# A hybrid decoder step on eight cores: another order in the first input projections, and 13 normed blocks turned by DMA

### Which function is being tuned?

```python
h = rmsnorm(x, norm_mix)
proj = h @ w_in                       # 1024 -> u | gb | gc | v, 512 each
d, new_pool = multi_scale_pool(u)     # trailing means over 2/4/8/16, minus the token
a = einsum('btgc,gcd->btgd', d, w_pool) * pool_scale
conv, new_conv = causal_dwconv(gc * v, conv_w)      # 3 taps
x = x + concat([a, gb * conv]) @ w_out
h = rmsnorm(x, norm_ffn)
up = h @ w_up                         # 1024 -> 2 * 2816
upc, new_ffn = causal_dwconv(up, ffn_conv_w) + ffn_conv_b
val, gate = split(upc)
x = x + (silu(gate) * val) @ w_down
y = rmsnorm(x, norm_final)
```

### Which lines change?

Several things move in the first pass, and 13 blocks are turned in another way.

- The scaled blocks of tile 3's first norm (4) and the first three blocks of the second norm of tiles 1, 2 and 3 (9) are turned by a DMA transpose from `hbuf`, issued by SyncE; VectorE then multiplies the gain in, in place (`weigh`). `hbuf` has four buffers instead of three. The windows issue these turns and the `weigh` in a new order (`s2_tail`, `n1_two`).
- In the first pass: the taps of a short convolution are issued a pair later (`late`), the adds of one pooling sum earlier than its mean, two pairs' small products go to a `G` bank instead of a `TR` bank, the first tap and the history of the small convolution go from VectorE to ScalarE, the four `fold` come behind the first three pairs of tile 1, and there are more filler matmuls at the start.
- The third weight load is issued ahead of the state loads, two input blocks wait for another weight, and two of the six late loads of `w_down` move behind the 15th and the 19th weight load.

```diff
-        hbuf = [sb(f"hbuf{i}", [128, D], BF16) for i in range(3)]
+        hbuf = [sb(f"hbuf{i}", [128, D], BF16) for i in range(4)]
...
-                 reads=[("W", i // 2)], writes=keys, dsem=f"D_xt1_{i}")
+                 reads=[("W", (0, 0, 2, 2)[i])], writes=keys, dsem=f"D_xt1_{i}")
...
-        RES_AFTER = {4: (0, 1), 5: (2, 3), 7: (4,)}
+        RES_AFTER = {4: (0, 1), 5: (2, 3), 7: (4,), 14: (13,), 18: (14,)}
         TMP0 = NW + 7
-        LATE = list(range(9, 15))
+        LATE = [9, 10, 11, 12]
         TMP_RES = {TMP0 + i: 5 + i for i in range(4)}
-        W_AFTER = {0: [("x1", 0)], 1: [("x1", 2)], 2: [("W", 1)], 3: [("xrot", 1)], 4: [("wdown", 6)]}
+        W_AFTER = {0: [("x1", 0)], 1: [("x1", 2)], 2: [("W", 1)], 3: [("xrot", 1)], 4: [("wdown", 5)]}
...
+            def turn_dma():
+                P.op("sp", lambda e: e.dma_start_transpose(out=dstT[:, :, col0:col0 + 128], in_=hb[:, :]), reads=[hk],
+                     writes=dstkeys, dsem=f"D_turn{HKI[hk]}")
+
+            def weigh():
+                dst = dstT[:, :, col0:col0 + 128]
+                P.op("dve", lambda e: e.tensor_tensor(
+                    out=dst, in0=dst, in1=cst_sb[:, gcol:gcol + 8].unsqueeze(2).to_broadcast([128, 8, 128]), op=ALU.mult),
+                    reads=["cst"], writes=dstkeys)
+                hfree.append(HKI[hk])
+            if dma:
+                return Steps(scale, turn_dma, weigh)
+
...
+            return norm_transpose(src, 128, sk, hb, hk, dst, i * 128, C_G1, keys(i), power, act_scale, dma=(s >= 3))
...
-        U_AT = ({3: (2.5, 1, 4), 2: (4, 2, 5), 1: (5, 4, 8), 0: (7, 7, 8)}, {3: (1,), 2: (2,), 1: (4,), 0: (8,)},
+        U_AT = ({3: (2.5, 1, 4), 2: (3, 2, 5), 1: (5, 4, 8), 0: (7, 7, 8)}, {3: (1,), 2: (2,), 1: (4,), 0: (8,)},
...
-            def smalls(self, slot):
-                i = trctr[0] % 2
-                trctr[0] += 1
+            def smalls(self, slot, main=False):
+                if main:
+                    g = galloc(2)
+                    h = SmallBank(G[g], gk(g), gt(g), lambda: gdone(g))
+                else:
+                    i = trctr[0] % 2
+                    trctr[0] += 1
+                    h = SmallBank(TRF[i], ("TR", i), ("TRt", i), lambda: None)
                 for half in range(2):
-                    mm_feat(slot, half, hTs, ["hTs"], NSM, TRF[i][:, half * NSM:(half + 1) * NSM], ("TR", i))
-                return i
+                    mm_feat(slot, half, hTs, ["hTs"], NSM, subT(h, half), h.key)
+                return h
 
             def pair(self, slot, free):
...
-                gsm = self.smalls(slot) if small else None
+                gsm = self.smalls(slot, pi in (2, 3)) if small else None
                 for half, (kind, j) in enumerate(pair):
                     self.slots[(kind, j)] = (gg[half], gsm, half)
+                if self.mid is not None:
+                    self.mid()
+                    self.mid = None
                 if free:
                     release(slot)
+                self.run_late()
                 for half, (kind, j) in sorted(enumerate(pair), key=lambda t: POST_RANK[t[1][0], "v" in (pair[0][0], pair[1][0])]):
...
+                        early = s == 0 and j == 3
+                        self.hold.append((0 if early else at[0], fin_u[0]))
+                        self.hold.append((at[0], fin_u[1]))
...
-                        rest = small_cv(j, gsm, half) if small else None
-                        main_cv(s, j, g, bs)
-                        if rest is not None:
-                            rest()
+                        late_s = small_cv(j, gsm, half) if small else (lambda: None)
+                        late_m = main_cv(s, j, g, bs)
+                        self.late += [late_s, late_m]
...
+                if s != 1:
+                    self.run_late()
+
+            def run_late(self):
+                while self.late:
+                    self.late.pop(0)()
...
+            return norm_transpose(x1[r], 128, [("x1", r)], hb, hk, aT, i * 128, C_G2, [("aT", k, i) for k in range(8)],
+                                  act_scale=(s == 0), dma=(s >= 1 and i < 3))
...
+        def s2_tail(s, n2):
+            for i in range(len(n2), 4):
+                n2.append(s2_block(s + 1, i))
+                if i >= 1 and n2[i - 1].fns:
+                    n2[i - 1].step()
+                    n2[i - 1].step()
+            gab = (galloc(), galloc())
+            s4_mm(3, ALLK[0:8], True, False, gab)
+            n2[3].step()
+            for i in (0, 1):
+                n2[i]()
+            s4_mm(3, ALLK[8:16], False, False, gab)
+            n2[3].step()
+            n2[2].step()
+            s4_mm(3, ALLK[16:NFF], False, True, gab)
+            return lambda: s4_post(s, 3, gab)()
+
...
+            def n1_two(i):
+                if nx2 is None:
+                    return
+                for n in (i, i + 1):
+                    pb.append(norm1_block(nx2, n))
+                for n in (i, i + 1):
+                    pb[n].step()
+                for n in (i, i + 1):
+                    pb[n].step()
+
+            def n1_weigh(i):
+                for p in pb[i:i + 2]:
+                    p.step()
+            n1_two(0)
             if nx2 is not None:
-                pb[0].step()
-                pb[1].step()
...
+                s4_block(s, i)()()
                 load_x1(s + 1, i + 1)
-            if s == 0:
-                s4_small()()
-                free_slots.extend(range(NW, NW + 7))
-                pump()
-            n2 = []
-            for i in range(4):
-                n2.append(s2_block(s + 1, i))
-                if i == 0:
-                    pb.pop(0)()
-                if i >= 1:
-                    n2[i - 1].step()
-                if i >= 2:
-                    n2[i - 2].step()
-            gab = (galloc(), galloc())
-            s4_mm(3, ALLK[0:8], True, False, gab)
-            n2[3].step()
-            n2[2].step()
-            s4_mm(3, ALLK[8:16], False, False, gab)
-            n2[3].step()
-            s4_mm(3, ALLK[16:NFF], False, True, gab)
-            return lambda: s4_post(s, 3, gab)()
+                if i == 1:
+                    n1_weigh(0)
+                    n1_two(2)
+            n1_weigh(2)
+            return s2_tail(s, [])
...
+        pump(3)
...
-        keep_busy(8)
+        keep_busy(24)
         nb.append(norm1_block(0, 2))
         nb[2].step()
         nb[1].step()
+        keep_busy(10)
         nb[2].step()
         nb.append(norm1_block(0, 3))
         nb[3].step()
+        keep_busy(16)
         S, T = Stage1(0), Stage1(1)
         ws = [next_weights()]
         S.cols(0, ws[0], 0, 256)
@@ -1312,12 +1348,13 @@
         nbs = norm_transpose(xs_sb[0:NSM, :], NSM, ["xs"], hs, "hs", hTs, 0, C_G1, ["hTs"])
         nbs.step()
         ws.append(next_weights())
+        nbs.step()
         S.cols(1, ws[1], 0, 512)
-        nbs.step()
         S.pair(ws[0], False)
         nt = [norm1_block(1, i) for i in range(2)]
         nt[0].step()
         nt[1].step()
+        S.flush(2.5)
         S.pair(ws[1], False)
 
         def S_main(pi):
@@ -1332,38 +1369,43 @@
         def T_pair():
             T.pair(ws[T.pi], True)
         S_main(2)
+        nt += [norm1_block(1, i, act_scale=True) for i in range(2, 4)]
         nt[0].step()
+        nt[2].step()
         nt[1].step()
-        nt += [norm1_block(1, i, act_scale=True) for i in range(2, 4)]
-        nt[2].step()
         nt[3].step()
         S_main(3)
         S_pair()
         nt[2].step()
-        nt[3].step()
-        S.flush(2.5)
+        S.mid = nt[3].step
+        S_pair()
         scale_wpool()
-        S_pair()
         S_pair()
         for i in range(3):
             T_pair()
-            fold(i)
             if i == 0:
                 load_res(9)
                 load_res(10)
             S_pair()
+            T.run_late()
+        fold(3)
         S.flush(8)
+        fold(2)
         sample_state_outputs_s1()
         load_states_s3()
         load_x1(1, 0)
         T_pair()
-        fold(3)
+        fold(1)
+        T.run_late()
         T_pair()
+        fold(0)
         n2 = [s2_block(0, 0)]
         T_pair()
+        T.run_late()
         n2.append(s2_block(0, 1))
         n2[0].step()
         T_pair()
+        T.run_late()
         n2[0].step()
         n2.append(s2_block(0, 2))
         n2[1].step()
```

More of the change, by code:

```diff
@@ L524, in __call__, with norm_transpose @@
                     self.step()
-        def norm_transpose(src, nrows, srckeys, hb, hk, dstT, col0, gcol, dstkeys, power=False, act_scale=False):
+        def norm_transpose(src, nrows, srckeys, hb, hk, dstT, col0, gcol, dstkeys, power=False, act_scale=False, dma=False):
             hbv = hb[0:nrows, :]
@@ L567, in v3 @@
             return ap.rearrange("p (a b) -> p a b", b=b)
-        hfree = [0, 1, 2]
-        HKI = {("hb", i): i for i in range(3)}
+        hfree = [0, 1, 2, 3]
+        HKI = {("hb", i): i for i in range(4)}
```

(121 more changed lines are left out.)

1 line of the change is left out of this document (removed).

### What did one profiled run look like?

One profiled execution on the slowest core, in us unless ns is written; L12 is line 12 of the kernel. 1 busy time (PEld: TensorE's weight loads), 2 busy tenths in 40 slices (PEclk: granted clock), 3 DMA queues, 4 the chain that ended last, 5 costly groups with the idle time before them and its releaser, 6 DMA issues.

```text
span 726.4 us, 12730 instructions; the slowest of 8 cores (720.1 to 726.4 us)
## 1 busy us (share of the span) xinstructions
PE 689.3 (95%) x3788; PEld 334.7 (46%) x3788; DVE 492.2 (68%) x846; ACT 347.0 (48%) x809; POOL 215.5 (30%) x414
## 2 busy tenths in 40 slices
PE   5869799889999999999999999999999999999996
PEld 4534345445554454444444444444444444444442
DVE  4277767578886245788878566877777276888724
ACT  4344342567775112877643233766621234666521
POOL 2242100467774000455431000444420001443300
PEclk8989899989999999999999999999999999999999
DMA  8998593887787456999989430999987212980002
GB/s 198 234 170 125 97 214 62 131 146 132 126 137 152 67 164 166 172 189 187 184 150 164 145 117 1 177 166 163 155 144 123 105 71 54 162 135 1 4 29 88
DMA packets 26742, 94.62 MB, mean 130 GB/s; under 512 B 3358, under 2 KB 3742, under 8 KB 26674
## 3 DMA queue, kind: packets, MB, share of 16 engines
q0 software_dynamic: 18288, 66.59, 56.5%
q1 hardware_dynamic: 8242, 26.95, 11.1%
q10 hardware_dynamic: 144, 0.26, 0.1%
HBM read 150.36 MB, written 10.01 MB: 221 GB/s over the span
## 4 chain that ended last, share of the span: by engine, by line
PE 82%; DMA 7%; DVE 5%; issue 2%; ACT 2%; DVEq 0%; SPq 0%; ACTq 0%; POOL 0%; POOLq 0%
PE G L598 53%; PE G L905 12%; PE G L906 12%; DMA wslot<-w_str 3%; DMA yp<-x1b 3%; PE TR L598 2%; PE TR L554 2%; PE G L1142 1%; DMA x1b<-xp 1%; DVE w_down_sb L769 1%; DVE arena L769 1%; ACT hbuf L496 0%; DVE arena L830 0%; DVE arena L842 0%; DVE actT L558 0%
## 5 line engine op out<-in xcount | busy, mean ns | idle before, releaser
L969 ACT ACTIVATE arena<-G,cst_sb 128x512 f32<-128x512 f32 x176 | 135.4, 776 | 86.2 <-PE G L598 85.1
L598 PE MATMUL G<-aT,wslot 128*128 128x512 bf16 x736 | 165.8, 383 | 1.3 <-DVE arena L1007 1.0
L998 DVE SCALAR_TENSOR_TENSOR arena<-G,cst_sb,arena 128x512 f32<-128x512 f32 x176 | 124.0, 747 | 43.7 <-ACT Esave L974 41.0
L598 PE MATMUL G<-aT,sm_arena 128*128 128x512 bf16 x672 | 146.8, 379 | 0.0
L1007 DVE SCALAR_TENSOR_TENSOR arena<-G,cst_sb,arena 128x512 f32<-128x512 f32 x176 | 125.5, 744 | 4.9 <-DVE OFp L1005 0.5
L905 PE MATMUL G<-w_down_sb,actT 128*128 128x512 bf16 x330 | 125.1, 379 | 0.0
L906 PE MATMUL G<-w_down_sb,actT 128*128 128x512 bf16 x330 | 125.1, 379 | 0.0
L978 POOL TENSOR_TENSOR actT<-arena 128x512 bf16<-128x512 f32 x88 | 95.5, 1086 | 72.9 <-ACT arena L976 60.9
L598 PEld LDWEIGHTS G<-aT,wslot 128*128 128x128 bf16 x736 | 71.3, 99 | 85.3 <-issue 4.9
L598 PEld LDWEIGHTS G<-aT,sm_arena 128*128 128x128 bf16 x672 | 65.7, 98 | 78.6
L496 ACT ACTIVATE hbuf<-x1b 128x1024 bf16<-128x1024 f32 x29 | 30.7, 1057 | 136.5 <-DVE x1b L868 110.8
(11 more groups left out here) (167 smaller groups left out, 775.2 us busy)
## 6 DMA issues: line engine op xcount, KB each, us to landing
wslot<-w_str POOLq DMA_DIRECT2D x58, 512.0 KB, 7.3
sm_arena<-w_str POOLq DMA_DIRECT2D x50, 512.0 KB, 7.4
x1b<-xp SPq DMA_DIRECT2D x13, 512.0 KB, 5.0
yp<-x1b SPq DMA_DIRECT2D x12, 512.0 KB, 3.9
w_down_sb<-w_down POOLq DMA_DIRECT2D x11, 512.0 KB, 10.3
xrot<-xp SPq DMA_DIRECT2D x10, 512.0 KB, 6.3
w_down_sb<-w_str POOLq DMA_DIRECT2D x4, 512.0 KB, 18.9
w_out_sb<-w_out POOLq DMA_DIRECT2D x4, 512.0 KB, 15.0
```

The costliest lines, as they stand in the source:

```text
L598: ins = e.matmul(out_ap, lhsT=wslot[slot][:, k, half * 128:(half + 1) * 128], rhs=rhsT[:, k, c0:c0 + ncols], start=(k == 0), stop=(k == nk ...
L969: P.op("act", lambda e, tp=tp, g=g, c=c, h=h: e.activation(out=tp[:, h, 2:514], in_=G[g][:, :], func=AF.Identity, scale=cc(C_FW + 3 * c), ...
L998: P.op("dve", lambda e, g=g, c=c, h=h: e.scalar_tensor_tensor(out=tp[:, h, 1:513], in0=G[g][:, :], scalar=cc(C_FW + 3 * c + 1), in1=tp[:, ...
```

### How fast was the old version?

| | before |
|---|---|
| median of 3 runs | 730.68 us (727.58 to 747.07) |
| profiled execution | 728.0 us |
| span of its slowest core (3) | 726.4 us |
| PE busy | 689.3 us (95%) |
| DVE / ACT / POOL busy | 492.2 / 347.0 / 215.5 us |
| DMA moved | 94.62 MB, mean 130 GB/s |
| mean granted TensorE clock, core 3 | 0.978 |
| chain that ended last, share of the span | PE 82%, DMA 7%, DVE 5%, issue 2%, ACT 2% |

### What was expected?

TensorE was taken to bound the kernel from about 150 us on, with gaps before. Turns 5.9, gaps 6 and clock 1, less 2 for moved waits, gave about 11 us off 729 to 730: 718.5 us, 8 in 10 between 709 and 728.

### What happened to the run time?

The edit saved 1.7% of the run time.

The changed kernel takes 716.68 us (715.95 to 717.10, 4 runs) against 728.83 us before (727.58 to 730.68, 3 runs): ratio 0.983, 95% interval 0.980 to 0.986. That is 12.2 us less, 1.7%. In some executions, as in the 747.07 us of before, the cores of one die run at a lower granted clock and longer than the others; they are left out of every comparison here.

What follows compares the result with a forecast made beforehand.

Steps and rivals of the forecast that it cites:

- The turns: On TensorE's path: 13 groups of 8 transposes, 0.45 us each, moved to DMA are worth 5.9 us if blocks land in time.
- The strongest way to be slower: Before stage 3: turns issued some 10 us ahead land after 16, costing about 6 us in each of three windows; about 742 us.
- The first pass: 19.9 us of TensorE gaps before 150 us: later taps and folds, less VectorE work, two loads moved back win about 6 us.
- a steadier clock: TensorE's granted clock, 0.86 to 0.95 in the stretches with gaps before 150 us: steadier, worth 1 us.
- given back: Set against the gains: about 2 us lost to waits that move elsewhere.
- The failed step: TensorE's 8.0 us idle between 25 and 50 us: the new order supplies it while VectorE catches up; loads fill DMA (share 1.03).
- The loads: Two loads moved back in the first pass let the weights of stage 3 come sooner; counted within the 6 us from gaps.

### Why was the prediction right, and where its reasons were not?

The prediction, 718.5 us, was close to the measured 716.7 us. The gain of 12.2 us has two causes of about equal weight: 13 blocks turned by DMA instead of TensorE, 5.5 us, and a first pass in which TensorE waits less before 50 us, 6.7 us.

- **The turns.** The prediction took 5.9 us off TensorE's path, 13 groups of transposes of 0.45 us each, on the ground that TensorE has no gaps after 150 us. That step held: with the 13 turns by TensorE again, and all else as changed, the kernel took 722.2 us, 5.5 us more, and the cores' mean span grew by 5.3 us. The price is small: on the slowest core a turn by DMA lasts 1.2 us in the median and lands 3.0 us after its issue (6.3 at most), and VectorE's multiplication by the gain takes 1.218 us in SBUF as it took 1.219 us from PSUM. TensorE waited for a turned block on three of the eight cores, once each: 0.2, 0.9 and 1.4 us.
- **The strongest way to be slower** was that the turns land late beside the loads of weights, after 16 us, and hold stage 3 up. It came, but small, and in one window of the three. In the last one nothing is near: the last turn is issued at 586.8 us, lands in 3.6 us and is needed at 594.3 us. In the first one, ahead of tile 1's stage 3, the third turn landed after 4.7 to 7.2 us on the eight cores, and the three waits above are for it. The margin is thin: with the fillers and the small tile's turn at the start as before, the same turn took 10.1 us on one core, and TensorE waited 4.2 us for it.
- **The first pass** was put at 6 us from the gaps, 1 us from a steadier clock and 2 us given back, 5 us in all; it was 6.7 us. The size was nearly right and the split was not, so that the sum came close is in part luck. The prediction gave the 6 us to taps issued a pair later, less VectorE work, later folds and two loads moved back. With the taps and folds as before the cores' mean span grew by only 1.5 us (time 718.7 us), with the loads as before by 1.0 us (718.0 us). The larger part lies in what it priced at 1 us or left out: with the small products of two pairs in the `TR` banks again the mean grew by 2.9 us (721.7 us), and with the fillers and the small tile's turn at the start as before by 2.1 us (720.9 us). The four together, 7.5 us, account for the 6.7 us of the first pass by the same measure (12.0 less the turns' 5.3). They are not clean prices: the means of 1.5 and 1.0 us are smaller than what the executions of those kernels differ by (2.1 and 1.2 us), and longer waits for a block turned by DMA are in the larger two, 0.9 of the 2.1 us and 0.6 of the 2.9 us in the profiled executions. The smaller VectorE work was not put back alone; the sum leaves little for it, but that is not shown.
- **The bank.** The failed step was to read the gap between 25 and 50 us as TensorE waiting for VectorE's work and for loads; the prediction has no term for the bank. More than a third of it was a wait for a place to write: small products and turns took the two `TR` banks in turn, so each had to wait for a readout. In the kernel before, on its slowest core, the small products of the third pair began 1.9 us late for that reason and a turn behind them 1.1 us late, 3.0 of the 8.0 us of the gap; in a `G` bank they and the turns run back to back.
- **The clock.** Before, TensorE was busy for 2.8 of the 8 us from 9 to 17 us, with gaps of 1.2 to 2.6 us, and the granted clock from 17 to 22 us was 0.57, near the lower of its two levels (1.2 and 2.4 GHz): the first 32 products took 4.8 us. With 50 filler matmuls instead of 8 it was busy for 6.0 of 8 us, the clock was 1.00, and the same products took 2.8 us (on seven cores; on the eighth 4.4 us). The Trainium skill, page "TensorE: Matmul & The Clock Gate", section "Part 1: The HAM clock gate", says that a gate sets TensorE's clock by how busy it has been recently, and names these two levels; this trace agrees, 4.8 against 2.8 us. How much of the 2.0 us reaches the end by itself is open: the run with the fillers alone as before puts it between 0 and 2.3 us in the mean of the cores. The clock fell a second time in the kernel before, to 0.50 from 46 to 52 us behind the waits of the bank, and tile 1's first 16 products took 4.6 us; in the changed kernel it stays at 1.00 there and they take 3.6 us. So the prediction's 1 us for a steadier clock is not to be parted from the waits.
- **The loads.** The prediction let the weights of stage 3 come sooner by two loads moved back. They hardly do: TensorE waited 2.2 us for them in the mean of the cores before and waits 2.0 us now (2.6 us in the changed kernel with the order of loads as before); four cores of the changed kernel still wait 2.3 to 2.8 us in one piece. What the new order brought is the third weight: with the order as before TensorE waited up to 7.0 us for it in the faster start. But the pairs from 43 us on now wait 1.2 to 6.5 us for weights of their own, and of it all 1.0 us is left.
- **Given back.** Tile 1's first pair starts 6.7 us earlier, tile 0's stage 3 5.9 us; the 0.8 us between are the part lost to waits that moved, where 2 us were put down.

### What carries over to other kernels?

Where one engine is busy without a gap for most of the span, a job taken from it is worth what it held that engine, if the other way lands well before it is needed: here 0.42 us of time for each block turned by DMA (5.5 / 13). Read that margin in the window where it is thinnest and on every core: on the slowest core here it cost 0.2 us, on another 1.4 us, and 4.2 us in a kernel that differed only at its start. In a stage with gaps, read for each wait what kind of thing is missing (an operand, a place to write, a warm clock) before pricing the cure: the bank that two users shared was worth about twice what the moved taps and folds were (2.9 against 1.5 us). Where a time is that of the slowest of several cores, compare means over the cores as well: putting the start back cost 2.1 us in the mean and 4.2 us in the time. And where a row names an engine whose work ends all the time, look whether a load landed just then: the four longest waits for a weight in the changed kernel's stage 3, 2.3 to 2.8 us, stood under ScalarE.

### What did the runs show that was not expected?

- A DMA transpose of a 128 x 1024 bf16 block (256 KB) from SBUF to SBUF lands in 3.0 us in the median, where a weight load of 512 KB beside it takes 7.3 us.
- The parts do not add up in the time as they do in the mean. Undone one by one, the turns, start, bank, taps with folds, and loads cost 5.5, 4.2, 5.0, 2.0 and 1.3 us of time, 18 us in all, where undoing everything costs 12.2; in the mean of the cores they cost 12.8 us of 12.0. The excess has a place: with the start, the bank, or the taps and folds undone, the slowest core of the profiled execution is the one that waits longest for the third block turned by DMA in the first window, 4.2, 3.1 and 2.1 us, against 0.2 us on the slowest core of the changed kernel. Why that turn lands after 4.7 us on one core and after 10.1 us on another is not shown; weight loads and input blocks are on their way beside it on both.
